# Six steps between the small blocks' rows and their product in a DeltaNet layer's first round, and other places in the order for levels, taps, squares, gates and mLSTM rows

## The chip, the core and the metric

The kernel runs on one core of a Trainium2 chip. The metric is the device time of one execution in microseconds (us); lower is better. The median of three runs before the change is 3736.59 us (3735.51 to 3737.8).

The engines are named as in the profile: PE is TensorE (PEld its weight loads), DVE VectorE, ACT ScalarE, POOL GpSimd, and SP the engine whose queue issues most transfers (SPq).

## What is computed

The reference runs two transformer blocks one after the other on a sequence of 512 positions with 1024 channels, in float32. The first block (differential and chunked attention, then an expert lookup) isn't touched. The second puts 16 learned positions in front (528 in all) and has two layers, each a mixer and a feed-forward network. The mixer of the first is a gated DeltaNet, that of the second an mLSTM:

```python
def gated_deltanet(h, w_in, w_conv, a_log, dt_bias, w_norm, w_out):
    proj = h @ w_in
    qkv, z, beta_pre, a_pre = jnp.split(proj, ...)
    qkv = causal_conv_silu(qkv, w_conv)                  # 4 taps
    q, k, v = jnp.split(qkv, ...)
    q = l2_norm(q.reshape(...)) * (GDN_HEAD_DIM ** -0.5)  # k as well
    beta = jax.nn.sigmoid(beta_pre)
    g = -jnp.exp(a_log) * jax.nn.softplus(a_pre + dt_bias)
    o = chunk_gated_delta_rule(q, k, v, g, beta)
    o = rms_norm(o, w_norm) * jax.nn.silu(z.reshape(...))
    return o.reshape(b, t, GDN_V_DIM) @ w_out

def chunk_gated_delta_rule(q, k, v, g, beta):             # 9 chunks of 64
    cum = jnp.cumsum(g, axis=-1)
    decay = jnp.exp(jnp.where(causal, cum[..., :, None] - cum[..., None, :], -jnp.inf))
    a = jnp.where(strict, jnp.einsum('bhnid,bhnjd->bhnij', k_beta, k) * decay, 0.0)
    sol = lax.linalg.triangular_solve(a + eye, rhs, ...)  # unit lower triangular
    ...
    def step(state, xs):
        v_new = u_c - jnp.einsum('bhck,bhkv->bhcv', w_c, state)
        o = jnp.einsum('bhck,bhkv->bhcv', q_c, state) + jnp.einsum('bhij,bhjv->bhiv', attn_c, v_new)
        state = state * last_c[..., None, None] + jnp.einsum('bhck,bhcv->bhkv', k_c, v_new)
```

The mLSTM (`chunk_mlstm`) has the same form: gates per position, their cumulative sums, and a scan over nine chunks.

## The kernel before

**How the work is tiled.** The 16 value heads of the DeltaNet layer share 8 query and key heads, so the layer is worked off in 8 parts p, each one query and key head and two value heads. For a part, six blocks of 128 channels are projected: n = 0 is q, 1 is k, 2 and 3 are the two v, 4 and 5 the two z. The positions go in two halves of 272 and 256. A weight (or activation) is split into a rounded part and a rest (`wh`, `wl`; `Xh`, `Xl`), and a product is the sum of three matmuls. One *dense step* is such a triple for one block of 128 rows of the weights; a projection of one half takes 8 steps.

**What sets the order.** A planner runs over the whole kernel first and writes one list of operations (`do(kind, ...)`); each engine then carries out its own part of the list in that order, and semaphores hold it back where a result or a buffer is missing. In the layers of interest the list comes from `merge(*streams)` (line 246). Each stream is a generator with a weight; the stream of which the smallest share is done goes on until its next `yield` (which can count several steps). So operation number s of a stream with weight w falls at dense step N·s/w in a round with N dense steps, and between equals the first stream goes ahead.

**Rounds.** The DeltaNet layer runs in rounds t = 0 to 9 (loop at lines 1757 to 1765), from 1852 us of the profile on. Rounds 3 to 7 have 128 dense steps and the same work each. They start at 2050, 2152, 2251, 2350 and 2449 us. A round holds these streams:

- `dense_gdn(t)` (line 1499): the projections q, k, v of part t (64 steps), z of part t-2 (32) and the output product of part t-3 (32). Behind each projection of q, k and v ScalarE evicts it to `xc` (`gdn_take`), of which there is one buffer; VectorE then does the four taps of the convolution into `yc` (`conv`, tap 3 first, tap 0 last; tap 0 gives `xc` back). For q and k follow the silu and the squares on ScalarE (`l2_squares`, with `conv_qk`), their sums on TensorE (`rt`), the inverse root, and the scaling. `after(k, f)` puts f in the list k-1 dense steps behind the eviction.
- `gates_gdn` (line 1470, only t = 0): the products for beta and a (`ba`), softplus, cumulative sums; `rows_out` writes rows to a scratch in DRAM; `gdn_dup` (GpSimd copies, TensorE multiplies) spreads rows; `gdn_exp` takes exponentials; `rows_in` and `beta_in` (SP) read the rows back as `dd`, `qe` and `sq` tiles.
- `levels_gdn(t-1)` (line 1599): the triangular inverse of part t-1 for all nine chunks in three groups g. In order: `keys_twice`, `decay`, `pair` (TensorE product, VectorE: `bb`, `dd`; it uses the `sq` tile of beta), `own_blocks` (GpSimd), `keys_out` (TensorE transposes, ScalarE `ke`), `own_sums` and `own_rows` (VectorE: the rows of 8x8 blocks), `own_inverse` (TensorE: their product), `substitute` (VectorE, tile `ux`, two parts), `own_spread` (GpSimd), `own_turned`, and the levels `level_x`, `level_t` 3 to 5; `queries` (GpSimd) stands with level 3.
- `scans(t)`: first `out_gdn(t-3)` (line 1669: squares and norm of the output, then `gdn_gate` for the three groups, VectorE, written to `z`), then `scan_gdn(t-2)` (line 1701: for each of nine chunks `scan_r` (`rc`, VectorE), `scan_v` (`vn`, ScalarE), `scan_s` (`st`, VectorE), each behind TensorE products). In its first two steps the split of the gated output for the output product is done (`ogh`, `ogl`).

Banks of PSUM for these products come from a ring of five (`PA`) in the order in which they are given back. Splits of the next weights (`wh` on ScalarE, `wl` on VectorE) stand between.

**mLSTM.** The same pattern, rounds t = 0 to 4 (lines 1983 to 1989), 3095 to 3343 us: `gates_ml` (line 1823) in round 0, `out_ml` (line 1910) and `chain_ml` (line 1927) in the later ones; `rows_done` and `turn_gate` finish a third of the output.

Of the kernel before, what the change touches and what calls it, by code (L numbers as in the profile page):

```python
# [359 lines left out]
def build(nc, X, out, scratch, scratch2, scratch3):  # L360
    ctx = ExitStack()
    with ctx:
# [863 lines left out]
        for m, (a, b) in enumerate(pairs):  # L1226
# [9 lines left out]
            c, d = pairs[m + 1] if m < 15 else (0, 0)  # L1236
# [262 lines left out]
        def dense_gdn(t):  # L1499


            later = []

            def step():
                for x in later:
                    x[0] -= 1
                while later and later[0][0] <= 0:
                    later.pop(0)[1]()

            def after(k, f):  # L1510
                later.append([k, f])
                later.sort(key=lambda x: x[0])

            def l2_squares(p, n):
                do("conv_qk", p, n)
                RT.take((p, n))
                for hf, (a, b) in enumerate(HALVES):
                    squares_ahead(("l2", p, n, hf), RT.at[p, n][:, a:b], RT.before[p, n], YC.at[p, n][:, a:b], 1.0,
                                  ("silu", p, n))

            def l2_scale(p, n):
                (QS, KS)[n].take(p)
                do("l2", p, n)
                YC.give((p, n), ("qk", p, n, 1))
                RT.give((p, n), ("qk", p, n, 1))

            def convolve(p, n, tap):
                if tap == 3:
                    YC.take((p, n))
                do("conv", p, n, tap)  # L1530
                if tap == 0:
                    XC.give((p, n), ("conv", p, n, 0))

            def silu_v(p, n):
                do("conv_v", p, n)
                YC.give((p, n), ("vd", p, n, 1))

            for p, ns in ((t, (0, 1, 2, 3)), (t - 2, (4, 5))):
                if not 0 <= p < 8:
                    continue  # L1540
                if p == t - 2:
                    while p < 7 and not ZG.can():
                        yield 0
                    if p < 7:
                        ZG.take(p)
                for n in ns:
                    s = slab("w_gdn", 6 * p + n)
                    if n == 2:
                        while not VD.can():
                            yield 0  # L1550
                        VD.take(p)
                    for hf, (a, b) in enumerate(HALVES):
                        g = PJ[p, n, hf] = group(PD, by_slab(s), of_x(a, b), b - a, lambda k, a=a: xa(a, k))
                        for _ in dense(g):
                            step()
                            yield 1
                        if n < 4 and not hf:
                            XC.take((p, n))
                        do("gdn_take", p, n, hf)
                        given_back(g, "gdn_in", p, n, hf)  # L1560
                        if hf and n < 4:
                            for tap in range(4):
                                after(4 - tap + 3 * (n == 0), lambda p=p, n=n, tap=tap: convolve(p, n, tap))
                            if n < 2:
                                late = 3 * (n == 0)
                                after(12 + late, lambda p=p, n=n: l2_squares(p, n))
                                after(18 + late, lambda p=p, n=n: [sums_now(("l2", p, n, hf)) for hf in range(2)])
                                after(20 + late, lambda p=p, n=n: [do("rms_inv", ("l2", p, n, hf)) for hf in range(2)])
                                after(22 + late, lambda p=p, n=n: l2_scale(p, n))
                            else:  # L1570
                                after(8, lambda p=p, n=n: silu_v(p, n))
                        step()
                        yield 1
                    done_with(s, g)
            p = t - 3
            if 0 <= p < 7:
                while p not in out_ready:
                    yield 0
                ws = [slab("gdn_out", 2 * p + e) for e in range(2)]
                oh, ol = OX.at[p]  # L1580
                for fb in range(8):
                    for a, b in HALVES:
                        g = group(PD, [(w, fb) for w in ws],
                                  lambda e, a=a, b=b: (oh[:, e, a:b], ol[:, e, a:b]), b - a,
                                  lambda e, p=p: (("ogl", p, e),))
                        for _ in dense(g):
                            step()
                            yield 1
                        do("resid", g, fb, a, b)
                        given_back(g, "resid", g)  # L1590
                        step()
                        yield 1
                for s in ws:
                    done_with(s, g)
                OX.give(p, ("dense", g))
            for _, f in later:
                f()

        def levels_gdn(p):
            TB.take(p), KE.take(p)  # L1600
            yield 12 if p == 0 else 2
            do("keys_twice", p)
            if p < 3:
                for g in range(2):
# [20 lines left out]
                do("own_sums", p, g)  # L1625
            yield 1
            do("own_rows", p)
            yield 1
            PA.take(("own", p))
            do("own_inverse", p)  # L1630
            do("substitute", p, 0)
# [2 lines left out]
            PA.give(("own", p), ("ux", p))  # L1634
            for g in range(3):
                do("own_spread", p, g)
            yield 3
            for g in range(3):
                do("own_turned", p, g)
                yield 1  # L1640
# [28 lines left out]
        def out_gdn(p):  # L1669
# [12 lines left out]
            yield 2  # L1682
            sums_now(("out", p, 2))
            inverse(2)
            yield 1
            gate(0)
            yield 1
            gate(1)
            yield 1
            gate(2)  # L1690
            yield 1
            OX.take(p)
            VD.give(p, ("og", p, 2, 1))

# [62 lines left out]
        for t in range(10):  # L1757
            streams = [(dense_gdn(t), 64 * (t < 8) + 32 * (2 <= t < 10) + 32 * (t > 2))]
            if t == 0:
                streams.append((gates_gdn(), 19))  # L1760
            if 0 <= t - 1 < 8:
                streams.append((levels_gdn(t - 1), 34 + 3 * (t == 1)))
            if t > 1:
                streams.append((scans(t), 7 * (t > 2) + 26 * (t < 10)))
            merge(*streams)
# [142 lines left out]
            PA.give(("mt", p, g), ("mog", p, g, 1))  # L1908

        def out_ml(p):  # L1910
            rows_done(p, 2)
            yield 1
            turn_gate(p, 0)
# [13 lines left out]
        def chain_ml(p):  # L1927
# [26 lines left out]
            for c in range(9):  # L1954
# [6 lines left out]
                if c:  # L1961
                    ST1.give((p, c), ("mo", p, c))
                yield 1
                if c in (3, 6):
                    rows_done(p, c // 3 - 1)
                if c % 3 == 2:
                    do("ml_stats", p, c // 3)
                if p == 3 and c in (5, 8):
                    turn_gate(3, c // 3 - 1)
            if p == 3:  # L1970
                for e in range(2):
                    do("ml_split", 3, e, 0)
# [10 lines left out]
        for t in range(5):  # L1983
            streams = [(dense_ml(t), 64 * (t < 4) + 32 * (1 <= t < 5) + 32 * (t > 1))]
            if t == 0:
                streams.append((gates_ml(), 18))
            if t:
                streams.append((chains(t), 10 * (t > 1) + 26 * (t < 5)))
            merge(*streams)
        def last_third():  # L1990
            yield
# [1810 lines left out]
```

How the kernel before makes its waits and increments, by code:

```python
    def wait_ge(self, name, *key):  # L101
        if self.q is None:
            return
        v = self.signals.value[name, key]
        sem = SHARED.get(name, name)
        if v > self.seen.get(sem, 0):
            self.q.wait_ge(self.signals.sem(sem), v)
            self.seen[sem] = v
# [121 lines left out]
def clear(engine, ring, key):  # L230
    for signal in ring.before[key]:
        engine.wait_ge(*signal)
    return ring.at[key]
# [1800 lines left out]
            def fence(i):  # L2035
                pe.drain().then_inc("fence_pe", i)
                for e in ENGINES[1:]:
                    pe.wait_ge("fence_" + e, i)
# [1 line left out]
            def constants():  # L2040
                pe.wait_ge("ones", 1)
                for _ in range(WARM):
                    pe.mm(PS[7][:, 0:128], ONES, ONES)
# [1 line left out]
            def constants_in():  # L2045
                pe.wait_ge("const", 1)
# [1 line left out]
            def dense(g, k):  # L2048
                G = GROUPS[g]
                if k == 0:
                    clear(pe, G.ring, ("g", g))
                out = PS[G.ring.at["g", g]][:, 0:G.width]
                n, ko = G.weights[k]
                s, (hi, lo) = SLABS[n], WS.at[n]
                pe.wait_ge("w_lo_" + s.lo, n, ko // s.parts * s.parts)
                for signal in G.needs(k):
                    pe.wait_ge(*signal)
                xh, xl = G.x(k)
# [17 lines left out]
            def rms_total(key):  # L2076
                ps = PS[clear(pe, PA, key)][:, 0:RMS[key][2]]
                pe.wait_ge("sq", *key, 0)
                pe.mm(ps, ONES, RT.at[key][:, 0:RMS[key][2]]).then_inc("ssum", *key, 0)
```

## Time and profile before

| | us |
|---|---|
| median of three runs | 3736.59 |
| profiled execution, whole | 3736.62 |
| its span (first to last instruction) | 3734.8 |
| TensorE busy | 3534.3 (95%) |
| VectorE busy | 2404.5 (64%) |
| ScalarE busy | 1572.7 (42%) |
| GpSimd busy | 706.5 (19%) |
| mean granted clock of TensorE, share of full speed | 0.972 |
| TensorE busy in rounds t = 0 / 1 / 2, of 59 / 62 / 79 us | 55.48 / 48.50 / 75.70 |
| TensorE busy in one of rounds t = 4 to 7, of 99 us | 87.27 |

The busy times are sums over the span, and an engine that isn't busy is either waiting or has nothing to do; what a wait costs is seen on TensorE, the engine that is nearly always busy. The granted clock has two levels: 1.00 is 2.4 GHz and 0.50 is 1.2 GHz, and a stretch in which both occur shows a value between them. A matmul on 256 columns has a recorded length of 0.28 us at the first and of 0.41 us at the second.

In a timeline, a line holds the start, the duration, the engine, the kernel's line and operation, out<-in, and in brackets how long the engine had stood idle before and what released it. Equal instructions in a row stand together (x2).

### The profile page before, as it was taken

How to read it: one execution, taken by the hardware profiler on the slowest of the kernel's cores; microseconds unless marked ns; L12 is line 12 of the kernel's file. 1: busy time of each engine (PE TensorE's matmuls, PEld its weight loads, DVE VectorE, ACT ScalarE, POOL GpSimd, SP SyncE). 2: the span in 40 equal slices, each digit the busy share in tenths (PEclk: the TensorE clock that was granted, in tenths of full speed). 3: DMA queues.
4: the chain of work that ended last, by engine and by line, in shares of the span. 5: the costliest groups of instructions: out<-in, count | busy, mean ns of one | idle time of the engine just before them, and what ended most of it. 6: DMA issues, size and time to landing. Idle time of an engine off the chain costs nothing. (4 is left out here: it accounts for less than half of the span.)

```text
span 3734.8 us, 55766 instructions
## 1 busy us (share of the span) xinstructions
PE 3534.3 (95%) x22201; PEld 3232.7 (87%) x22201; DVE 2404.5 (64%) x4784; ACT 1572.7 (42%) x2931; POOL 706.5 (19%) x562
## 2 busy tenths in 40 slices
PE   8999999999998999999889888888899999999999
PEld 6777878999998999999888788888799998987888
DVE  6664348997867888888856676676552423455342
ACT  5555333436873333333354344442441424554231
POOL 0000003776343242433111111111000001100000
PEclk9999999999999999999989999999999999999999
DMA  3222223777889998989432122221222321222231
GB/s 125 63 68 68 90 85 121 243 238 245 265 263 355 327 334 312 350 315 350 166 77 57 52 64 65 59 62 38 69 85 85 97 74 46 69 80 79 91 101 68
DMA packets 232579, 541.97 MB, mean 145 GB/s; under 512 B 18792, under 2 KB 120936, under 8 KB 232320
## 3 DMA queue, kind: packets, MB, share of 16 engines
q1 hardware_dynamic: 128848, 355.38, 29.5%
q0 software_dynamic: 37440, 136.33, 10.2%
q10 hardware_dynamic: 66032, 46.68, 4.0%
q8 instruction: 177, 2.90, 0.3%
q14 instruction: 82, 0.67, 0.1%
HBM read 492.08 MB, written 46.25 MB: 144 GB/s over the span
## 5 line engine op out<-in xcount | busy, mean ns | idle before, releaser
L111 PE MATMUL bank<-Xh,wh 128*128 128x384 f32 (+3 forms) x3424 | 1176.8, 344 | 42.1 <-DVE Xl L138 21.9
L111 PE MATMUL bank<-Xl,wh 128*128 128x384 f32 (+3 forms) x3424 | 1114.4, 325 | 0.0
L111 PE MATMUL bank<-Xh,wl 128*128 128x384 f32 (+3 forms) x3424 | 1114.0, 325 | 0.0
L132 ACT ACTIVATE wh<-raw 128x1024 fp32r<-128x1024 f32 (+1 forms) x632 | 587.8, 953 | 662.3 <-PE bank L111 557.3
L138 DVE TENSOR_TENSOR wl<-raw,wh 128x1024 fp32r<-128x1024 f32 (+1 forms) x539 | 580.9, 1096 | 401.6 <-ACT wh L132 398.0
L111 PEld LDWEIGHTS bank<-Xh,wh 128*128 128x128 f32 x3424 | 663.4, 194 | 120.3 <-issue 69.0
L111 PEld LDWEIGHTS bank<-Xl,wh 128*128 128x128 f32 x3424 | 664.7, 194 | 27.4 <-issue 1.9
L111 PEld LDWEIGHTS bank<-Xh,wl 128*128 128x128 f32 x3424 | 661.9, 193 | 29.7
L138 DVE TENSOR_TENSOR H<-H,bank 128x272 f32<-128x272 f32 (+3 forms) x379 | 181.9, 482 | 302.6 <-PE bank L111 299.5
L111 PE MATMUL bank<-aah,wh 128*128 128x384 f32 x1024 | 350.2, 342 | 14.1 <-DVE wl L138 12.2
L111 PE MATMUL bank<-aal,wh 128*128 128x384 f32 x1024 | 347.7, 340 | 0.0
L111 PE MATMUL bank<-aah,wl 128*128 128x384 f32 x1024 | 343.8, 336 | 0.0
L138 POOL TENSOR_TENSOR wl<-raw,wh 128x1024 fp32r<-128x1024 f32 x93 | 232.3, 2499 | 483.4 <-ACT wh L132 483.1
L111 PE MATMUL bank<-fh,wh 128*128 128x256 f32 (+2 forms) x784 | 247.5, 316 | 0.0
L111 PE MATMUL bank<-fh,wl 128*128 128x256 f32 (+2 forms) x784 | 247.3, 315 | 0.0
L111 PE MATMUL bank<-fl,wh 128*128 128x256 f32 (+2 forms) x784 | 247.2, 315 | 0.0
L111 PEld LDWEIGHTS bank<-aah,wh 128*128 128x128 f32 x1024 | 193.4, 189 | 22.5 <-DVE wl L138 14.0
L188 POOL DMA_INDIRECT row<-in_v_rows,idx x128 | 159.4, 1245 | 268.3 <-DVE acc L148 238.6
L111 PEld LDWEIGHTS bank<-aah,wl 128*128 128x128 f32 x1024 | 194.7, 190 | 0.0
L111 PEld LDWEIGHTS bank<-aal,wh 128*128 128x128 f32 x1024 | 194.7, 190 | 0.0
L188 POOL DMA_INDIRECT row<-in_u_rows,idx x128 | 151.8, 1186 | 206.9 <-DVE row L184 186.2
L184 DVE SCALAR_TENSOR_TENSOR row<-row,xt 128x1024 f32<-128x1024 f32 x128 | 174.8, 1372 | 12.7 <-DMA row<-in_u_rows,idx 12.7
(353 smaller groups left out, 5595.9 us busy)
## 6 DMA issues: line engine op xcount, KB each, us to landing
raw<-in_u SPq DMA_DIRECT2D x128, 512.0 KB, 4.4
raw<-in_v SPq DMA_DIRECT2D x128, 512.0 KB, 5.4
raw<-in_up SPq DMA_DIRECT2D x64, 512.0 KB, 3.7
raw<-in_down SPq DMA_DIRECT2D x64, 512.0 KB, 3.6
scratch<-gb ACTq DMA_DIRECT2D x12, 2048.0 KB, 10.9
gj<-scratch SPq DMA_DIRECT2D x32, 768.0 KB, 8.0
raw<-in_w_gdn SPq DMA_DIRECT2D x48, 512.0 KB, 3.6
raw<-in_w_att SPq DMA_DIRECT2D x36, 512.0 KB, 3.6
```

The costliest lines, as they stand in the source:

```text
L111: return Issued(self, self.q and self.q.matmul(out, l, r, start=start, stop=stop), 1)
L132: return Issued(self, self.q.activation(out, in_, func, **kw), 1)
L138: return Issued(self, self.q and self.q.tensor_tensor(out, a, b, op), 1)
L184: return Issued(self, self.q and self.q.scalar_tensor_tensor(out=out, in0=a, scalar=1.0, in1=b, op0=ALU.mult, op1=ALU.mult, accum_out=tota ...
L188: return Issued(self, self.q and self.q.indirect_dma_start(out, None, in_, bass.IndirectOffsetOnAxis(ap=rows, axis=0)), 16)
```

## The change

The operations stay the same; their places in the list change.

- First round's part (p = 0) in `levels_gdn`: the stream starts with a `yield` of 4 instead of 12, and between `own_rows` and `own_inverse` stands a `yield` of 7 instead of 1, so that six more steps lie between the two. Its weight is 33, not 37.
- In all rounds the weight of `levels_gdn` is 33 instead of 34, with 2 instead of 3 behind `own_spread`.
- The taps of q come two dense steps earlier, and the squares of q and k two steps earlier.
- `gdn_gate` comes one step of the scan stream later.
- `gates_gdn` has weight 16 instead of 19, `gates_ml` 14 instead of 18.
- In the mLSTM `out_ml` begins with a `yield`, the chains' weight is 11 instead of 10, and in the chains `rows_done` and the gates of the last part are moved.

```diff
@@ dense_gdn
                             for tap in range(4):
-                                after(4 - tap + 3 * (n == 0), lambda p=p, n=n, tap=tap: convolve(p, n, tap))
+                                after(4 - tap + (n == 0), lambda p=p, n=n, tap=tap: convolve(p, n, tap))
                             if n < 2:
                                 late = 3 * (n == 0)
-                                after(12 + late, lambda p=p, n=n: l2_squares(p, n))
+                                after(10 + late, lambda p=p, n=n: l2_squares(p, n))
@@ levels_gdn
-            yield 12 if p == 0 else 2
+            yield 4 if p == 0 else 2
             do("keys_twice", p)
...
             do("own_rows", p)
-            yield 1
+            yield 7 if p == 0 else 1
             PA.take(("own", p))
             do("own_inverse", p)
...
                 do("own_spread", p, g)
-            yield 3
+            yield 2
             for g in range(3):
                 do("own_turned", p, g)
@@ out_gdn
             inverse(2)
-            yield 1
+            yield 2
             gate(0)
             yield 1
             gate(1)
             yield 1
             gate(2)
-            yield 1
             OX.take(p)
@@ rounds of the DeltaNet layer
             if t == 0:
-                streams.append((gates_gdn(), 19))
+                streams.append((gates_gdn(), 16))
             if 0 <= t - 1 < 8:
-                streams.append((levels_gdn(t - 1), 34 + 3 * (t == 1)))
+                streams.append((levels_gdn(t - 1), 33))
@@ out_ml
+            yield 1
             rows_done(p, 2)
@@ chain_ml
-                if c in (3, 6):
+                if c in (4, 7):
                     rows_done(p, c // 3 - 1)
                 if c % 3 == 2:
                     do("ml_stats", p, c // 3)
-                if p == 3 and c in (5, 8):
-                    turn_gate(3, c // 3 - 1)
+                if p == 3 and c in (6, 8):
+                    turn_gate(3, c // 8)
@@ rounds of the mLSTM
             if t == 0:
-                streams.append((gates_ml(), 18))
+                streams.append((gates_ml(), 14))
             if t:
-                streams.append((chains(t), 10 * (t > 1) + 26 * (t < 5)))
+                streams.append((chains(t), 11 * (t > 1) + 26 * (t < 5)))
```

## Rows read from the trace of the kernel before

**Rows 1.** The page's first part: busy us, share of the span, instructions.
```profile
PE 3534.3 (95%) x22201; PEld 3232.7 (87%) x22201; DVE 2404.5 (64%) x4784; ACT 1572.7 (42%) x2931; POOL 706.5 (19%) x562
```

**Rows 2.** Waits of TensorE by releaser: us in total, times, longest us.
```profile
PE bank L111 <- ACT vn L132: 25.8, 8, 6.5
```

**Rows 3.** Timeline of TensorE, 2363 to 2396 us.
```profile
2363.10 0.28 PE L111 MATMUL bank<-Xh,wl 128*128 128x256 f32 x1
2367.93 0.77 PE L111 MATMUL bank<-dd,vn 128*128 128x128 f32 x2 [4.55 <-ACT vn L132]
...
2369.74 0.41 PE L111 MATMUL bank<-Xl,wh 128*128 128x256 f32 x1
...
2374.77 0.46 PE L111 MATMUL bank<-rc,tb 128*128 128x128 f32 x2 [0.84 <-DVE rc L148]
...
2384.19 0.46 PE L111 MATMUL bank<-rc,tb 128*128 128x128 f32 x2 [1.10 <-DVE rc L148]
...
2394.00 0.69 PE L111 MATMUL bank<-st,qk 128*64 128x128 f32 x4 [4.25 <-DVE st L148]
```

**Rows 4.** Timeline of VectorE, 2359 to 2368 us.
```profile
2359.70 1.10 DVE L148 SCALAR_TENSOR_TENSOR z<-vd,cols,ro 128x192 f32<-128x192 f32 x2
...
2362.33 0.55 DVE L138 TENSOR_TENSOR bb<-bank,dd 128x384 f32<-128x384 f32 x1
...
2364.97 0.74 DVE L148 SCALAR_TENSOR_TENSOR z<-vd,cols,ro 128x192 f32<-128x192 f32 x2
2365.63 1.56 DVE L148 SCALAR_TENSOR_TENSOR yc<-xc,cols,yc 128x528 f32<-128x528 f32 x2
2367.10 0.83 DVE L158 TENSOR_REDUCE own<-tb 128x24 f32<-128x384 f32 x1
```

**Rows 5.** Timeline of ScalarE, 2361 to 2372 us.
```profile
2361.15 0.89 ACT L132 ACTIVATE ke<-bank,lc 128x128 f32<-128x128 f32 x3 [2.91 <-PE bank L114]
2367.22 0.40 ACT L132 ACTIVATE xc<-bank 128x272 f32<-128x272 f32 x1 [5.19 <-DVE yc L148]
2367.51 0.27 ACT L132 ACTIVATE vn<-bank 128x128 f32<-128x128 f32 x1
...
2369.03 1.28 ACT L132 ACT_TABLE_LOAD   x1
...
2371.06 0.74 ACT L132 ACTIVATE rt<-yc 128x272 f32<-128x272 f32 x2
```

**Rows 6.** Timeline of VectorE in round t = 1.
```profile
1931.27 0.56 DVE L138 TENSOR_TENSOR bb<-sq,bb 128x384 f32<-128x384 f32 x1 [3.10 <-DMA sq<-scratch]
...
1934.13 1.28 DVE L138 TENSOR_TENSOR wl<-raw,wh 128x512 fp32r<-128x512 f32 x2
...
1938.23 0.68 DVE L138 TENSOR_TENSOR tb<-own,cst 128x504 f32<-128x504 f32 x1
```

**Rows 7.** Timeline of TensorE in rounds t = 0 to 2.
```profile
1884.44 2.15 PE L111 MATMUL bank<-cst,dup 16*128 16x16 f32 x18 [2.23 <-POOL dup L155]
...
1939.05 2.02 PE L111 MATMUL bank<-tb,cst 128*128 128x504 f32 x2 [4.80 <-DVE ux L155]
...
2001.01 0.48 PE L111 MATMUL bank<-vn,ke 64*128 64x128 f32 x2 [1.72 <-DVE ux L138]
```

**Rows 8.** Timeline of SP's queue around the start of round t = 1.
```profile
1901.76 0.38 SPq L192 DMA_DIRECT2D dd<-scratch  x1
```

**Rows 9.** Timeline of TensorE in the mLSTM's first round.
```profile
3116.41 2.14 PE L111 MATMUL bank<-cst,dup 8*128 8x8 f32 x18 [1.35 <-POOL dup L155]
...
3124.82 0.56 PE L111 MATMUL bank<-Xh,wh 128*128 128x272 f32 x1 [1.97 <-DVE wl L138]
```

**Rows 10.** Stretches: from:to, length, busy us of PE, PEld, DVE, ACT, POOL, granted clock.
```profile
2384.20:2389.50 5.30, 5.30 (x40) 4.97 (x40) 4.84 (x9) 4.65 (x10) 4.22 (x4) 1.00 0.00 0
2002.80:2006.80 4.00, 4.00 (x24) 3.45 (x23) 2.36 (x5) 3.48 (x6) 4.00 (x5) 0.59 0.02 4
3130.00:3340.00 210.00, 209.51 (x1698) 204.27 (x1698) 99.07 (x226) 108.90 (x283) 21.71 (x24) 0.98 0.21 66
```

## The prediction

> **What bounds the kernel now.** I read the page first: TensorE is busy for nearly all of the span [rows 1], so time is to be had only where it stands still or runs at half clock. The view of waits sorted by releaser comes next; among the waits of the layers that the change touches, the output chain of the DeltaNet scan stands first (vn: 25.8 us in 8 waits, the longest 6.5) [rows 2]. Then the timeline of TensorE in one regular round (2350 to 2449 us, t = 6): five stalls, of 4.55, 0.84, 1.10, 4.25 and 0.98 us, of which the first four stand in [rows 3]. The same five stand in t = 4, 5 and 7, each a period of 99.0 us apart; in t = 3 the first is the 6.5 of [rows 2]. The reader is to see in [rows 3] that each stall ends with a small product of the scan, released by a VectorE or ScalarE result: these engines aren't full, but their queues hold the result behind other work. VectorE's and ScalarE's timelines of the same stretch say which work [rows 4, 5].
>
> The first stall, step by step. TensorE's next matmul needs vn, which ScalarE evicts at 2367.51, after the eviction xc of a projection at 2367.22 [rows 5]. That one had waited 5.19 us for VectorE's tap 0, since xc has a single buffer: the two last taps (1.56) start at 2365.63 [rows 4]. Ahead of them on VectorE stand gate 1, the third pair product and gate 2. So it is an order of VectorE's queue that costs 4.55 us.
>
> **Regular rounds, t = 3 to 7.** With levels' weight at 33 and the gates one step later, VectorE's order becomes pair 0, pair 1, gate 0, split, taps 3 to 0, pair 2, gate 1, gate 2. Off the path to tap 0 go gate 1 (1.10), pair 2 (three of 0.55, from 2362.33) and gate 2 (0.74), 3.49 us [rows 4]; I take off 0.3 for the overlap of neighbours (gate 2 starts 0.66 ahead of the taps behind it, not 0.74) and 0.4 for the time that VectorE waits for pair 1's bank, where gate 0 filled in before: tap 0 ends about 2.8 us earlier. ScalarE gives 0.9 of it back: keys_out 0 (ke, 0.89), issued at 2361.15 ahead of the xc eviction, falls behind it (dense step 22.6 becomes 23.3, the eviction is at 23) and ahead of vn [rows 5]. vn comes 1.9 us earlier, the stall is about 2.65. In t = 3 it is the same mechanism, 6.5 to about 4.4. pair 2, gate 1 and gate 2 now stand ahead of own_sums and of the split; what is late next is the rc of the second stall: keys_out 2's 0.89 on ScalarE stands between the next xc eviction and the scan's output, and 0.84 of own_sums ahead of rc. I give that stall 1.3 instead of 0.84, a loss of 0.45; its bounds are 0 and 0.89. The third and fifth stall keep their order, and so does the fourth: taps of v0 run beside GpSimd's products, and st comes behind them [rows 3]. Sum: 1.9 - 0.45, about 1.5 us in each of four rounds, and about 2.0 in t = 3 (2.1 there with the smaller loss of a later rc): -8.0.
>
> SP's and GpSimd's queues in these rounds: the gates issue no transfer. beta 2 is issued behind pair 0, which keeps its place, and used by pair 2, which now comes 3 us later, so it is better covered than before; uncovered, it costs what it does in t = 1, up to 3.10 us [rows 6]. GpSimd's own_blocks 2 follows pair 2 and is needed by own_sums 2, eight steps behind: nothing, and without that cover about as much as pair 2 itself, three of 0.55 [rows 4].
>
> **First round, t = 0.** The gate stream goes from weight 19 to 16: ba at steps 4, 8, 12, 16, dup 0 at 32 instead of 26.9, dup 3 at 44 instead of 37, the exponentials and behind them rows_in and beta_in at 48 instead of 40.4. The 2.23 us stall for GpSimd's dup goes [rows 7], since dup comes five steps later; what is late next is the sum of the squares at step 35, whose ScalarE work (table load 1.28, silu, two squares 0.74, 2369.03 to 2371.80 in a regular round [rows 5]) now stands behind the cumulative sums' chain. I take -0.4 for the round; bounds: -2.2 (nothing late) and +2.
>
> **Second round, t = 1.** Here lies the named part: own_rows at step 23.3 and own_inverse at 36.85 instead of 34.6 and 36.3, so the 4.80 us stall, in which TensorE waited for VectorE's own_rows (1938.23) and ux, loses its cause [rows 7, 6]. But the head of the chain comes later. SP issued the blocks' rows from 1901.76 on [rows 8]; 7.6 dense steps of three matmuls, 0.36 us each, are 2.7 us, so from about 1904.5, and with what else stands in the queues up to 1908. Every later link hangs on it: decay and beta arrive, pair 0 gives its beta buffer back, the third beta transfer is issued, and pair 2 had waited 3.10 us for it, until 1931.27 [rows 6]. In the new order the pairs stand at steps 9.7 to 13.6, that is ahead of the taps of q (16 to 19) in VectorE's queue. So VectorE blocks in the pairs, with the taps, the split of the next weights and own_sums queued behind, and the squares for step 35 come some 8 us after pair 2: about 5 of VectorE (own_sums 0.83, split 1.28, four taps at 1.56 for two) and 3.2 of ScalarE (the eviction 0.40 and the chain of 2.8 above) [rows 4 to 6]. With pair 2 at 1932 to 1936 TensorE stands at step 35 until 1940 to 1944, and own_inverse ends 1 to 7 us later than the 1941.07 of before. I take +3, nearest to the issue 2.7 us later; bounds: -4.8 (the stall gone, nothing in its place) and +7.
>
> **t = 2.** substitute 1 falls behind two taps of k; the bank that it frees ended a stall of 1.72 us [rows 7]. Two taps are 1.56 [rows 4], of which part ran ahead of it before: +1, bounds 0 and +2. t = 8 and 9: no order of VectorE or ScalarE changes that a stall there hangs on: 0.
>
> **mLSTM.** The gate stream goes from 18 to 14: dup 0 no longer stands at once behind logf (stall 1.35) and the split of the next three slabs comes ahead of the dups; before, TensorE stood 1.97 us for it [rows 9]. I take -1.5; bounds: -3.3 (both gone) and +4 (the last dup and the exponential, left over behind the dense work, with no cover: twice the 2.14 of a dup). The chains at weight 11 and rows_done one step later move work by some three dense steps in rounds where TensorE is busy for 209.51 of 210 us [rows 10]: 0, +-0.5.
>
> **Sum.** -8.0 - 0.4 + 3 + 1 - 1.5 = -5.9. The profiled execution took 3736.62 us (span 3734.8 and 1.8 around it), 0.03 over the median of the three runs. Forecast 3730.7. A measurement of this kernel can tell about 0.2%, 7.5 us, from no change, so the likeliest case lies close to that bound.
>
> **Rivals.**
> A, the sum as above: 3730.7, own range 3726 to 3736.
>
> B, faster: the shorter stalls no longer drop the clock, and the first round hides its transfers. The granted clock was 1.00 (2.4 GHz) behind the 1.10 us stall [rows 10], while the first stall is followed by matmuls of 0.41 us, half clock, where 0.28 stands before it [rows 3]. Ten such matmuls cost 1.2 us; five rounds without them give 6 more, 3724.5, and with the stall of t = 1 gone and nothing in its place (-4.8 instead of +3) 3716.7. Against it: behind the 1.72 us stall of t = 2 the granted clock of a stretch was 0.59, partly the lower level, all the same [rows 7, 10], and 2.65 is longer. The Trainium skill (TensorE: Matmul & The Clock Gate, Part 1) says that the throttled state is the default and that activity releases it; by that a shorter stall helps only where the work around it stays dense, and the rows agree as far as they go.
>
> C, slower: the second stall drops the clock. It follows the first by 7 us, and it lengthens from 0.84 to 1.3, between the 1.10 us row that kept the clock and the 1.72 us row that didn't [rows 3, 7, 10]. Its price is that of some 15 matmuls at 0.41 for 0.28 [rows 3], about 1.9 us. In five rounds that is 9.5: -5.9 + 9.5 = +3.6, 3740.2, with the loss at its bound of 0.89 (2.2 more) 3742.4, and with the first round near its bound 3746. It decides from the point where the second stall behaves as the one at 2001.01 does rather than the one at 2384.19. For it: two evictions more stand on ScalarE between the releases. Against it: 1.3 is nearer to 1.10.
>
> D, the first round gives it back: rows_in issued from 1908 on, own_inverse 7 us later: -5.9 + 4 = -1.9, 3734.7. That the change doesn't do what it says (own_inverse still waits, for another input) is this case seen from the stall: it stays at 4 to 5 us, with another releaser.
>
> **Chances.** A 0.40 (0.18 of it faster by over 0.2%, 0.22 within), B 0.25 (faster), C 0.20 (0.08 within, 0.12 slower), D 0.15 (0.07 within, 0.08 slower, where mLSTM or t = 0 come out at their upper bounds too). Faster 0.43, same 0.37, slower 0.20. Leaving out the outer ends of B and C, the range is 3716 to 3745.
>
> **What would show it.** In the profile after: (1) the stall before the product dd, vn at about 2.6 us in t = 4 to 7, released by ACT vn, with tap 0 ahead of pair 2 on VectorE; (2) the next stall at 1.3, and whether the matmuls behind it take 0.28 or 0.41; (3) the fourth stall unchanged at 4.25; (4) in t = 1 the wait for ux gone and one for rt (the squares) at step 35 in its place, and SP's first dd transfer at 1904 or later; (5) the dup waits of mLSTM gone. The prediction is wrong if the first stall stays above 4 us (then vn waited for something else than tap 0), if it vanishes, or if t = 1 ends over 4 us earlier than before.

## The result, and the profile after

The changed kernel takes 3744.6 us (median of 20 runs, 3735.97 to 3750.33), the kernel before 3738.0 us in 20 runs of its own (3734.0 to 3741.9): a ratio of 1.0016 [1.001, 1.0022]. It is slower by 6 us where a gain of 5.9 was forecast. The profiled execution took 3743.87 us, span 3742.1, that is 7.25 us over that of before.

The following table, worked out from the traces, holds the time between the starts of the same dense products, which come in the same order in all kernels of this study: the first one of round t = 0 (1852.1 us before), of t = 1 (1911.2) and so on. R is the time from the start of round 0 to SP's first dd transfer. `e13` and `e14` are two of the experiments below. Each column is one execution; where two kernels have the same order in a stretch, it differs between executions by up to 4 us in t = 0 to 2 (t = 1 is 67.57 us after and 71.47 in `e15`) and by up to 2 us in a later round, as the clock doesn't fall at the same places each time. Round 0 itself starts between 1852 and 1862 us, so stretches are compared here and not whole profiles.

| us | before | after | e13 | e14 |
|---|---|---|---|---|
| R | 49.7 | 61.8 | 49.7 | 49.7 |
| t = 0 | 59.15 | 66.13 | 59.13 | 59.15 |
| t = 1 | 61.78 | 67.57 | 62.40 | 61.54 |
| t = 2 | 74.93 | 77.30 | 75.87 | 76.06 |
| t = 3 | 102.15 | 97.05 | 97.37 | 98.27 |
| t = 4 | 99.02 | 95.67 | 95.66 | 95.68 |
| t = 5 | 99.01 | 95.68 | 95.65 | 97.24 |
| t = 6 | 98.99 | 97.21 | 95.66 | 96.97 |
| t = 7 to the feed-forward network | 272.94 | 272.73 | 270.86 | 271.10 |
| feed-forward network | 374.97 | 373.41 | 373.43 | 373.43 |
| mLSTM, first 65 us | 65.10 | 73.37 | 64.98 | 64.98 |
| mLSTM, rest | 185.17 | 183.37 | 183.36 | 183.35 |

The change does both: t = 3 to 6 gain 13.6 us (102.15 + 99.02 + 99.01 + 98.99 less 97.05 + 95.67 + 95.68 + 97.21), t = 0 to 2 lose 15.1, and the mLSTM's first stretch loses 8.3. The feed-forward network isn't touched by any edit and takes 375.0 us in `e15` as it did before and 373.4 in `e1` as after: its 1.6 us are not the change's.

**The regular round.** TensorE's timeline after, round t = 6, the stalls only; it answers to [rows 3]:

```profile
2370.43 0.46 PE L111 MATMUL bank<-dd,vn 128*128 128x128 f32 x2 [2.32 <-ACT vn L132]
...
2377.00 0.46 PE L111 MATMUL bank<-rc,tb 128*128 128x128 f32 x2 [0.59 <-DVE rc L148]
...
2386.42 0.46 PE L111 MATMUL bank<-rc,tb 128*128 128x128 f32 x2 [1.10 <-DVE rc L148]
...
2396.22 0.70 PE L111 MATMUL bank<-st,qk 128*64 128x128 f32 x4 [4.25 <-DVE st L148]
```

The first stall is 2.32 us instead of 4.55, the second 0.59 instead of 0.84; the other two are as they were. VectorE's and ScalarE's timelines of the same round show why ([rows 4, 5] before):

```profile
2363.78 1.10 DVE L148 SCALAR_TENSOR_TENSOR z<-vd,cols,ro 128x192 f32<-128x192 f32 x2
2364.81 1.28 DVE L138 TENSOR_TENSOR wl<-raw,wh 128x512 fp32r<-128x512 f32 x2
2366.02 0.48 DVE L144 TENSOR_SCALAR yc<-xc,cols 128x528 f32<-128x528 f32 x1
2366.53 2.38 DVE L148 SCALAR_TENSOR_TENSOR yc<-xc,cols,yc 128x528 f32<-128x528 f32 x3
2368.83 0.55 DVE L138 TENSOR_TENSOR bb<-bank,dd 128x384 f32<-128x384 f32 x1
...
2370.43 1.76 DVE L148 SCALAR_TENSOR_TENSOR z<-vd,cols,ro 128x192 f32<-128x192 f32 x4
```

```profile
2368.95 0.40 ACT L132 ACTIVATE xc<-bank 128x272 f32<-128x272 f32 x1 [6.01 <-DVE yc L148]
2369.24 0.88 ACT L132 ACTIVATE ke<-bank,lc 128x128 f32<-128x128 f32 x3
2369.99 0.30 ACT L132 ACTIVATE vn<-bank 128x128 f32<-128x128 f32 x1
```

The four taps now run in one piece, ahead of pair 2 and of gates 1 and 2, and the ke eviction stands between xc and vn, as the prediction had it.

**The first round.** TensorE's timeline after, the dups and the sums of squares; [rows 7] has the dup of before:

```profile
1882.83 2.18 PE L111 MATMUL bank<-cst,dup 16*128 16x16 f32 x18
...
1888.37 2.10 PE L111 MATMUL bank<-rt,ones 128*128 128x272 f32 x4 [2.05 <-ACT rt L132]
...
1891.08 4.02 PE L111 MATMUL bank<-cst,dup 16*128 16x16 f32 x18
...
1898.01 4.02 PE L111 MATMUL bank<-cst,dup 16*128 16x16 f32 x18
...
1904.82 4.02 PE L111 MATMUL bank<-cst,dup 16*128 16x16 f32 x18
```

The view of stretches after (the third last number is the granted clock) and SP's queue behind it, with [rows 8]:

```profile
1890.00:1911.00 21.00, 21.00 (x93) 20.10 (x92) 3.65 (x7) 7.33 (x16) 1.28 (x2) 0.50 0.09 26
1920.00:1929.00 9.00, 9.00 (x78) 9.00 (x78) 4.65 (x9) 3.67 (x7) 0.00 (x0) 1.00 0.50 81
```

```profile
1914.87 0.38 SPq L192 DMA_DIRECT2D dd<-scratch  x1
```

The stall for GpSimd's dup is gone, one for the squares stands in its place, and then TensorE is busy all the time for 21 us, but at the lower level. The whole loss of the round is the clock's: TensorE is busy for 55.70 of 59.14 us before and for 62.69 of 66.14 after, so it waits 3.4 us in both, while the granted clock of the round falls from 0.82 to 0.72. Only behind the last dup come the exponentials and the rows: the first dd transfer is issued at 1914.87 instead of 1901.76. In round 1 VectorE waits for these rows, and TensorE for VectorE; VectorE's timeline, then TensorE's (the views of [rows 6, 7]):

```profile
1930.31 0.87 DVE L148 SCALAR_TENSOR_TENSOR dd<-dd,cc,cst 128x128 f32<-128x128 f32 x3 [5.59 <-DMA qe<-scratch]
1934.01 0.88 DVE L148 SCALAR_TENSOR_TENSOR dd<-dd,cc,cst 128x128 f32<-128x128 f32 x3 [2.82 <-DMA qe<-scratch]
...
1948.75 0.69 DVE L138 TENSOR_TENSOR tb<-own,cst 128x504 f32<-128x504 f32 x1
```

```profile
1936.73 0.90 PE L114 MATMUL bank<-cst,xr 128*128 128x128 f32 x3 [7.39 <-DVE dd L138]
...
1950.29 2.10 PE L111 MATMUL bank<-rt,ones 128*128 128x272 f32 x4 [4.98 <-ACT rt L132]
```

The wait for ux [rows 7] is gone, as meant; 7.39 and 4.98 us stand in its place.

**The mLSTM.** TensorE's timeline after, and two stretches of it ([rows 9] before):

```profile
3118.91 0.36 PE L111 MATMUL bank<-Xh,wh 128*128 128x272 f32 x1 [3.01 <-DVE wl L138]
...
3120.92 4.00 PE L111 MATMUL bank<-cst,dup 8*128 8x8 f32 x18
...
3130.43 2.17 PE L111 MATMUL bank<-cst,dup 8*128 8x8 f32 x18
...
3135.08 4.00 PE L111 MATMUL bank<-cst,dup 8*128 8x8 f32 x18
...
3139.99 1.64 PE L111 MATMUL bank<-cum,cst 8*128 8x192 f32 x4
```

```profile
3129.60:3132.60 3.00, 3.00 (x27) 2.84 (x25) 0.00 (x0) 0.00 (x0) 0.00 (x0) 1.00 0.00 0
3132.60:3135.00 2.40, 2.40 (x12) 2.25 (x12) 0.00 (x0) 0.39 (x2) 0.00 (x0) 0.57 0.00 0
3139.00:3150.00 11.00, 11.00 (x37) 9.00 (x36) 1.12 (x2) 2.63 (x10) 3.63 (x4) 0.50 0.10 39
```

Here the reader sees the clock fall without a stall: the second dup begins at the full rate (2.17 us), nothing waits, and the dense products behind it run at a granted clock of 0.57. The third dup then takes 4.00, and the products on cum 1.64 us. The kernel before has the same fall behind a dup of 2.17 us at 3129.16 (granted clock 0.50 from 3132.60 to 3135.90, TensorE busy all the time), but no dup follows, and from 3136 to 3150 it is 1.00. TensorE's waits in this first stretch are 0.6 us shorter after (3.01 us, against 3.64): here, too, all of the loss is the clock's (0.90 before, 0.79 after).

### The profile page after: what moved, and what is told of

Same layout as the page of the kernel before. It is cut to its first block and busy times, and to the rows that moved or that the text cites. A ratio compares the mean times of both kernels' runs of the same rounds, so it can differ in the third digit from the quotient of the medians.

```text
span 3742.1 us, 55773 instructions
## 1 busy us (share of the span) xinstructions
PE 3545.4 (95%) x22201; PEld 3240.1 (87%) x22201; DVE 2409.6 (64%) x4784; ACT 1565.5 (42%) x2927; POOL 704.5 (19%) x562
```

## The experiments

### Which part costs: one part undone at a time

`e1` to `e3` are the changed kernel with one edit each, `e4` with all three.

```diff
# e1, e4
-                streams.append((gates_gdn(), 16))
+                streams.append((gates_gdn(), 19))
# e2, e4
-            yield 4 if p == 0 else 2
+            yield 12 if p == 0 else 2
-            yield 7 if p == 0 else 1
+            yield 1
-                streams.append((levels_gdn(t - 1), 33))
+                streams.append((levels_gdn(t - 1), 33 + 4 * (t == 1)))
# e3, e4
-                streams.append((gates_ml(), 14))
+                streams.append((gates_ml(), 18))
```

> The changed kernel with one part undone: the gate stream of the first DeltaNet round has weight 19 again, not 16. Clock theory: in the changed kernel the four dup products stand four dense steps apart and take 4.02 us instead of 2.18 for the last three, TensorE runs at 1.2 GHz from 1890 to 1911 us, and the exponentials and the first rows_in behind them come 13 us late; with weight 19 the clock recovers between the dups as in the kernel before, SP issues the first dd transfer near 1902, and the time falls by 9 to 13 us, to about 3733. Order theory: the pairs ahead of the taps block VectorE in the second round whatever the gates do; then the wait of TensorE for dd in that round stays above 5 us and the time falls by less than 5 us.

Measured: 3739.05 us, 0.9994 [0.9983, 1.0004]. R 57.2, t = 0 62.06, t = 1 67.86, waits of 6.18 us for dd and 7.37 for rt. The time is 6 us under the changed kernel's median, or 8 by the two ratios, between the two forecasts. The first round is 4 us shorter, but R isn't back at 49.7, and the second round is no shorter. Neither theory holds alone.

> The changed kernel with the other part of the first two rounds undone: the levels of part 0 start after 12 yields again, one yield lies between own_rows and own_inverse, and their weight is 37; the gates keep weight 16. Clock theory: the rows still arrive 13 us late, so VectorE waits for them wherever the pairs stand, only the taps are no longer queued behind: 2 to 6 us less. Order theory: with the pairs behind the taps the wait is hidden as before, 9 us less or more.

Measured: 3742.9 us, 1.0007 [0.9998, 1.0017]. R 61.5, t = 1 64.19, t = 2 78.80: 1.9 us less than after in t = 1 and 2 together. That is the clock theory's side: the place of the pairs is a small part of the cost at most. Taken alone t = 1 is 3.4 us shorter than after, with the same R, so with late rows the early pairs do cost something.

> The changed kernel with the gate stream of the mLSTM at weight 18 again, not 14. Clock theory: the offset of the two kernels grows by 7 us between 3112 and 3155 us, where the changed kernel runs at 1.2 GHz because the dups are spread out; with 18 that goes, and the time falls by 5 to 8 us. Rival (the drop is an accident of this one execution, and the placing of the dups doesn't decide it): 0 to 2 us.

Measured: 3739.27 us, 0.9993 [0.9984, 1.0002]. The mLSTM's first stretch takes 64.95 us (73.37 after), so the loss there hangs on that weight, and the time falls by 5 (medians) to 9 us (ratios). The other traces agree: all with weight 18 have 64.9 to 65.1 us, all with 14 and the dups apart 73.4.

> The changed kernel with all three undone: gates 19, mLSTM gates 18, part 0's levels as before. What stays are weight 33 and the later gates in the rounds from t = 2 on, the earlier taps and squares of q, and the rows of the mLSTM's chains. By the offsets of the two traces (five regular rounds 3.3 us shorter each) the time is 14 to 17 us under the kernel before, about 3722. If the gain of the rounds were eaten by something later in the program, it would stay at 3735 or more.

Measured: 3724.33 us, 0.996 [0.9947, 0.9972], that is 15 us under the kernel before. The rounds t = 3 to 6 gain 11.7 us (13.6 after). R is 54.1, though, and t = 1 65.18: something else still delays the rows.

### What the regular rounds gain from

`e5` is `e4` with taps and squares back; `e6` and `e7` are `e5` with one more part back; `e8` is the changed kernel with the same edit as `e5`.

```diff
# e5 to e8
-     after(4 - tap + (n == 0), ...convolve
+     after(4 - tap + 3 * (n == 0), ...convolve
-     after(10 + late, ...l2_squares
+     after(12 + late, ...l2_squares
# e6
-            yield 2
+            yield 1
             gate(0)
...
             gate(2)
+            yield 1
# e7
-    levels_gdn(t - 1), 33 + 4 * (t == 1)
+    levels_gdn(t - 1), 34 + 3 * (t == 1)
```

> As the kernel with the three parts undone, and the taps of q and the squares of q and k back at their old places too; what stays is weight 33 and the later gates from round t = 2 on, and the rows of the mLSTM's chains. ScalarE theory: in the first round the earlier squares of k put a table load, a silu, two squares and a second table load (4.1 us, 1904.09 to 1908.16 in the run before this one) ahead of the exponentials that rows_in waits for; with them back SP issues the first dd transfer 49.7 us after the first round's start as in the kernel before (54.1 in the run with three parts undone), the second round takes 61.8 us (65.2 there), and the time is 3 to 5 us under that run, about 3720. Rival (the second round's loss there is an accident of the clock): no difference, 3724.

Measured: 3743.35 us, 1.0007 [0.9998, 1.0016]. Of the first rounds the theory holds (R 51.5, t = 1 61.72), but the time goes up by 19, as a regular round takes 99.3 to 100.7 us. TensorE's timeline there, round t = 4:

```profile
2179.19 0.77 PE L111 MATMUL bank<-dd,vn 128*128 128x128 f32 x2 [4.82 <-ACT vn L132]
```

The prediction put the new order down to the weight and the gates; the taps' edit, which holds in all rounds, is needed for it. With the taps at their old places pair 2 (2173.49 us) and gate 1 (2175.09) start between tap 2 and taps 1 and 0 (2176.11) on VectorE; their 2.6 us are about the difference of 4.82 and 2.33.

> The same, with gdn_gate back at its old place: of the regular rounds only weight 33 stays. If the gain of 3.3 us a round comes from gates 1 and 2 leaving the way of tap 0 (1.10 and 0.74 us of VectorE), a round takes about 97.5 us; if it comes from the third pair product leaving it (three of 0.55), about 97.3; if the one without the other gives nothing, because the other still stands ahead of the taps, 99.0.

Measured: 3746.14 us, 1.002 [1.0011, 1.0029]; a round takes 100.1 to 101.2 us, first stall 5.42. Weight 33 alone makes it longer than the 99.0 of before: ke is behind xc, gate 1 is still ahead of the taps, and pair 2 and gate 2 are ahead of the last two.

> The counterpart: the later gates with weight 34. By the same sum a round takes about 97.2 us where the two parts add up, 99.0 where both are needed. The second stall (rc) shortens with the part that takes work from VectorE's queue ahead of it.

Measured: 3738.14 us, 0.9998 [0.9989, 1.0007]; 96.9 to 98.4 us a round, first stall 3.91 to 3.95. The later gates are worth 0.6 us of that stall (4.55 before).

> The changed kernel with only the taps of q and the squares of q and k back at their old places; gates 16 and the levels of part 0 as changed. If the earlier squares are what makes the exponentials late, SP issues the first dd transfer some 4 us earlier than in the changed kernel (61.8 us after the round's start) and the time falls by 4; if the spread dups at half clock make it late, by less than 2, since the exponentials stand at step 48 behind everything.

Measured: 3766.52 us, 1.0073 [1.0057, 1.0088]. R is 61.4, so the squares hardly matter for it where the exponentials stand at step 48. The rounds are again 99.3 to 100.7 us: without the earlier taps and squares the change would have been 27 to 28 us slower than the kernel before.

### The best combination, and the first round's squares

`e9` has levels and gate streams as before, and the taps and squares of part 0 at their old places; `e10` has the squares of all parts there; `e11` is `e4` with part 0's taps and squares back.

```diff
# against the changed kernel: e9, e11 (e10: the taps' line alone, squares at 12)
-     after(4 - tap + (n == 0), ...convolve
+     after(4 - tap + (1 if p else 3) * (n == 0), ...convolve
-     after(10 + late, ...l2_squares
+     after((10 if p else 12) + late, ...l2_squares
```

> The kernel before with three parts of the change alone: gdn_gate one step later, and from part 1 on the taps of q two steps and the squares two steps earlier (part 0 keeps the old places), besides the rows of the mLSTM's chains. Levels (weight 34, 37 for part 0) and both gate streams are as before. Theory from the runs so far: the first stall of a regular round falls with the taps (4.8 us without, 2.3 with) and with the gates (5.4 without, 4.8 with), while weight 33 adds about 0.9 (3.9 with 34, 4.8 with 33, both without the earlier taps) through the ke evictions ahead of vn on ScalarE. So the stall should be about 1.4 us, a regular round about 94.8 us (99.0 before, 95.7 changed), the first three rounds as before (196 us), and the time about 3717. Rival: ScalarE's other work ahead of vn sets it, the stall stays at 2.3 and the time is 3721 or more.

Measured: 3730.94 us, 0.9978 [0.9969, 0.9987]; 96.6 to 98.1 us a round. The stall is not 1.4 but 3.42:

```profile
2174.99 0.46 PE L111 MATMUL bank<-dd,vn 128*128 128x128 f32 x2 [3.42 <-ACT vn L132]
```

With weight 34 pair 2 stands ahead of the last tap. So weight 33 isn't a loss of 0.9 for ke: together with the earlier taps it moves pair 2 (1.65) behind tap 0. The whole gain needs the three edits together; taps and gates alone give 0.9 to 2.4 us a round, and the taps alone were not run.

> The same with the squares of all parts at their old places: only taps, gates and the mLSTM's chains. If the first stall hangs on tap 0 alone, it equals that of the run with the earlier squares, and the two times differ by less than 2 us; if the squares' table load ahead of other evictions matters, a regular round differs by 0.5 us or more.

Measured: 3729.79 us, 0.9972 [0.9962, 0.9982]; the rounds differ by 0.3 us at most from `e9`. The squares of the later parts don't matter.

> The kernel with three parts undone (levels at 33 from t = 2 on and two steps behind own_spread, taps, squares, gates), with the taps and squares of part 0 alone at their old places. ScalarE theory for the first round: the second round falls from 65.2 to 61.8 us and SP issues the first dd transfer 49.7 us after the start instead of 54.1, so the time is 3 us under 3724; against the run with weight 34 the regular rounds are 0.9 us longer each.

Measured: 3727.32 us, 0.9962 [0.9948, 0.9976]; R 52.1, t = 1 62.19 (65.18 in `e4`), t = 0 61.59 (58.96): the second round is back at the level of before, the sum of the two 0.4 us shorter. The time is not the 3 us under `e4` that were expected (0.9962 against 0.996). R falls by 2.0 us, not 4.4. It is 49.7 to 52.1 in the nine traces whose first round has the order of before, and 54.1 and 57.2 in the two with weight 19 and the earlier squares (`e4`, `e1`): the squares do delay the rows, and single executions don't say by how much.

### Is it the spreading of the dups?

`e12` and `e15` issue the changed kernel's dups at the place of the first, without dense steps between. In `e12` the exponentials stay at step 48; in `e15` `ml_exp` also comes four steps of its stream earlier.

```diff
# e12 (e15 in gates_ml: one yield of 2 behind the dups, 5 instead of 1 behind ml_exp)
                 PA.give(("dup", n), ("dup", n, 1))
-                yield 1
+            yield 4
             do("gdn_exp")
```

> The changed kernel with the four dups of the first round issued without dense steps between them, at step 32, and the exponentials four steps behind. If the spread dups hold the clock down, the stretch at 1.2 GHz from 1890 to 1911 us shortens, dense steps behind the dups return to full rate near 1900, the first dd transfer is issued 4 to 8 us earlier and the first round takes 60 to 62 us instead of 66. If the clock falls because of the 2.05 us stall for the squares and stays down regardless, the round stays at 66.

Measured: 3740.0 us, 0.9999 [0.999, 1.0008]; t = 0 58.71, R 56.1. TensorE's timeline:

```profile
1892.26 2.18 PE L111 MATMUL bank<-cst,dup 16*128 16x16 f32 x18
1894.65 2.15 PE L111 MATMUL bank<-cst,dup 16*128 16x16 f32 x18 [0.21 <-POOL dup L155]
1897.10 7.83 PE L111 MATMUL bank<-cst,dup 16*128 16x16 f32 x36 [0.30 <-POOL dup L155]
```

The round is 7.4 us shorter, of which 1.5 are waits: the stall for the squares is gone as well, as they now stand behind the dups. The rest is the clock, 0.50 for some 13.6 us (1897.0 to 1910.6) instead of 27.2 (1887.1 to 1914.3 after). That the spacing and not that stall held it down is argued from the kernel before: its stall of 2.23 us [rows 7] is no shorter, and its clock was 0.50 for 13.4 us as well (1886.7 to 1896.8 and 1900.4 to 1903.7). But TensorE only comes earlier to the wait for the rows: it stands 9.71 us there, and t = 1 takes 72.74. Rounds 0 and 1 together gain 2.3 us.

> The changed kernel with the three dups of the mLSTM's gates issued without dense steps between them, at the place of the first. If spreading them holds the clock down, the mLSTM's first round takes 65 to 68 us instead of 73.4 and the products on cum behind it run at full rate (0.91 us, not 1.64). If the place is what matters (the split of three slabs ahead of them and TensorE's wait of 3.01 us for it), it stays within 2 us of 73.4.

Measured: 3739.47 us, 0.9991 [0.9981, 1.0]; the stretch takes 66.82 us instead of 73.37, with the same wait of 3.02 us for the split ahead of it:

```profile
3133.27 11.69 PE L111 MATMUL bank<-cst,dup 8*128 8x8 f32 x54
...
3152.20 0.91 PE L111 MATMUL bank<-cum,cst 8*128 8x192 f32 x4
```

Place and split aren't the cost; the spreading is. TensorE's waits are the same 3.0 us in both, so the earlier `ml_exp` doesn't explain it either.

### The named part with early rows, and the best version

`e13` is the changed kernel with gates 19, mLSTM gates 18 and part 0's taps and squares back; `e14` is `e11` with weight and gap of the levels as before in t = 1 and 2.

> The changed kernel with both gate streams at their old weights and the taps and squares of part 0 at their old places, so that the exponentials and the rows are as early as they can be; the named part stays (levels of part 0 start after 4 yields, six more steps between own_rows and own_inverse, weight 33). Against the run that differs from it only in the named part (first two rounds 61.6 and 62.2 us). If the second round is bound by the arrival of the rows alone, it takes 62 us here too. If the pairs ahead of the taps block VectorE even so, 64 to 66. If the six steps give back the wait for ux (5.6 us there), 57 to 59.

Measured: 3722.77 us (5 runs), 0.9958 [0.9944, 0.9973]. With R at 49.7 again t = 1 takes 62.40 us. The named part neither costs nor gains by more than the spread between executions (61.54 us in `e14`, which doesn't have it, with the same R): the wait for ux is gone, and another of 9.68 us stands in one piece where several were. VectorE's pair 2, ahead of it, waits for the third beta transfer as it did before (3.10 us [rows 6]); TensorE's line, then VectorE's:

```profile
1940.82 1.67 PE L111 MATMUL bank<-rt,ones 128*128 128x272 f32 x3 [9.68 <-ACT rt L132]
```

```profile
1931.68 0.56 DVE L138 TENSOR_TENSOR bb<-sq,bb 128x384 f32<-128x384 f32 x1 [2.97 <-DMA sq<-scratch]
```

> The regular rounds as in the changed kernel (weight 33, two steps behind own_spread, earlier taps and squares, later gates), rounds t = 0 to 2 and both gate streams as before, the mLSTM's chains as changed. Sum by the stages of the runs: first three rounds 196 to 199 us, regular rounds 95.7 to 97 us, mLSTM 65 and 183.4: about 3722, that is 16 us under the kernel before. If the third round's loss (79 to 80 us with weight 33, 75 to 76 with 34) is an accident of the clock, no gain over 3727.

Measured: 3721.06 us (5 runs), 0.9945 [0.9931, 0.9958]: the best of the study, 0.55% under the kernel before and, by the two ratios (0.9945 / 1.0016), 0.7% under the changed one. It isn't told apart from `e13` by these runs; the third round's 76.06 us against 79.90 in `e11` fits the expectation, but `e13` has 75.87 with weight 33, so that part stays open. The traces point to the steps behind `own_spread` more than to the weight: with 3 of them t = 2 takes 74.9 to 76.2 us (before, `e9`, `e10`, `e14`), with 2 it takes 77.2 to 79.9 in twelve traces, `e7` with weight 34 among them (79.40), and 75.87 in `e13` alone.

## Why the prediction was wrong

**What bounds the kernel, regular rounds: the mechanism was right, its size and its parts were not.** The stall came out at 2.32 us (2.65 forecast), with the order of VectorE's queue and the ke eviction as told. The term was -1.5 us a round; measured -3.35 in t = 4 and 5 (99.02 to 95.67), -1.8 in t = 6 and -5.1 in t = 3, where -2.0 was forecast. Of the difference in t = 4 and 5, 0.3 is the first stall, 0.7 the second (a loss of 0.45 forecast; 0.84 fell to 0.59 or less), 0.3 the fifth (0.98 to 0.66); the rest, some 0.5, goes with the clock, for which the sum had no term. In the 4 us that begin 0.6 to 0.7 us behind the end of the fourth stall the granted clock was 0.50 before and 0.69 and 0.70 after in t = 4 and 5; in t = 6, with the same stalls, it stayed at 0.50, and the round takes 1.5 us more. The fourth stall was unchanged, as told. In t = 7 to the feed-forward network the profiled execution gained 0.2 us, `e13` and `e14` 1.8 to 2.1. And the order was put down to the levels' weight and the gates, while `e5` and `e6` show that without the earlier taps these two give nothing.

**First round: the step that failed.** The forecast was -0.4, bounds -2.2 to +2; measured +7.0. It counted how many steps later each operation stands, at 0.36 us a step. It took the right stall (the dup's goes, the squares' comes), but did not price the dups at half clock, though TensorE's timeline of before has one of them there:

```profile
1888.73 4.02 PE L111 MATMUL bank<-cst,dup 16*128 16x16 f32 x18
```

R came out 12.1 us later, not 2.7 to 6. After, three of the four dups take 4.02 us instead of one: 3.7 us more (twice 4.02 less 2.18); the sums of squares and the dense steps between them, at 1.2 GHz as well, are the rest. In `e12`, without the spacing, most of it is gone.

**Second round: right in kind, mis-sized.** The forecast was that later rows block VectorE in the pairs, with the taps queued behind, +3 and at most +7; measured +5.8. The end of round 1 follows R: R and the sum of rounds 0 and 1 are 49.7 and 120.9 (before), 49.7 and 121.5 (`e13`), 52.1 and 123.8 (`e11`), 54.1 and 124.1 (`e4`), 56.1 and 131.5 (`e12`), 57.2 and 129.9 (`e1`), 61.8 and 133.7 (after). A microsecond of R costs about one. At R of 61.5 to 62.1 the sum spreads, though: 130.0 with the pairs at their old place (`e2`), 133.7 to 138.1 with them early (after, `e3`, `e8`, `e15`). The squares ahead of the exponentials were missed as a cause of R: in `e4` they put 4.1 us of table loads and squares ahead. And the named part gave nothing with early rows (`e13`): pair 2 still waits for the beta transfer, and the work behind it moves along.

**Third round: mis-sized.** +1 was forecast with an upper bound of +2; measured +2.4. The cause stays open (`e14`).

**mLSTM: the step that failed.** -1.5 forecast with an upper bound of +4; measured +8.3 in the first stretch, by the same mechanism (`e3`, `e15`). The dup's stall of 1.35 us went, but the wait for the split grew from 1.97 to 3.01 us, and the clock, which the term left out, took the rest. In the rest of the mLSTM 0 +-0.5 was forecast and -1.8 measured; every trace with the changed chains has it, at a granted clock of 1.00 instead of 0.99, and no run takes the chains' edits apart.

**The rivals.** B had the sign of the regular rounds and, in part, the cause: the clock gave some of the gain, but behind the fourth stall; behind the first, where B put it, it falls as before (0.72 over 5 us before, 0.66 after). (B's first sum is 3724.7, not 3724.5.) C named the clock, but at the second stall of a round, which became shorter, with the clock at 1.00 behind it (2377 to 2386 us). D named the first round's rows, at 6 us later (1908) instead of 12. None had the small products. That the 3744.6 lies inside the range of 3716 to 3745 is owed to the gain of the rounds, which hid a loss of 23 us.

## What to carry to other kernels

When steps of a set-up stage are spread out to hide them behind dense products, look at the granted clock behind each: small products behind which the clock falls can cost more through the dense work around them than by their own time; issued in one block they cost less of it here (5.9 and 6.6 us less in the two stages, waits not counted). Follow a moved step to the transfer that waits for it; where the next stage is bound by that transfer, every other edit there only moves the wait. And an edit written for one case (here n == 0) holds in every round in which that case occurs: price it there too.

## What the runs showed of the hardware that was not expected

The clock fell without any stall of TensorE: behind a dup of 18 products of 8 by 8 at the full rate (2.17 us at 3130.43) the granted clock of the dense products was 0.57, and where more such products followed before it rose, it stayed at 0.50 for 11 and 21 us in which TensorE never waited. Where none followed, in the kernel before, it was 1.00 from 3136 to 3150 us. In one block the later half of the dups runs at the lower level as well (36 in 7.83 us), but the dense products behind are free sooner. The Trainium skill (TensorE: Matmul & The Clock Gate, Part 1) says that the throttled state is the default and that activity releases it. By the profile's busy time the rows don't bear that out: TensorE is busy for all of these 21 us and stays at the lower level.
